# Norms by token halves: channel sums as products with ones, root and inverse on all partitions

### What is the reference?

```python
def rmsnorm(x, g):
    y = x * lax.rsqrt(jnp.mean(jnp.square(x), axis=-1, keepdims=True) + NORM_EPS)
    return y * g

for l in range(DEPTH):                                   # 2
    sh1, sc1, g1, sh2, sc2, g2 = adaln(c, ada_w[l], ada_b[l])
    h = rmsnorm(x, norm1_g[l]) * (1.0 + sc1) + sh1
    ...                                                  # four mixers on h @ w_in, merged with gates
    x = x + g1 * (merged @ w_o)
    h2 = rmsnorm(x, norm2_g[l]) * (1.0 + sc2) + sh2
    a, b = jnp.split(h2 @ w_ffn_in, 2, axis=-1)
    x = x + g2 * ((jax.nn.silu(a) * b) @ w_ffn_out)
y = rmsnorm(x, final_norm_g)
```

### Which lines change?

The sums are made with a full block of ones as the stationary operand, so that every partition gets the sum of each token; the root and the inverse are then taken on 128 x 640 values, in two halves of 320 tokens, into rms, which is the tile of an earlier square, and the scaling reads rms instead of PSUM. The transposes are gone. The last output chunk ahead of a norm is multiplied by token halves, so that its first half is done before its second, and residual and square follow by halves; only the first norm keeps its squares whole. In the second norm of a layer ScalarE's copy of a weight row, which stood ahead of the last square, now stands behind it. The three loads of the last modulation weights are issued from ScalarE's queue ahead of the output map instead of from SyncE's queue between its weight rows.

```diff
+        rms = sqt[0]
...
-                sy.wait_ge(lin[1], gate0(l) + N_GATE)
-                last_group = {4: (sm, ld_m, 0), 5: (smc, ld_m2, 4), 6: (smc3, ld_m2, 7)}
...
-                    if c in last_group:
-                        t, ready, first = last_group[c]
-                        n, first = t.shape[1], 8 * (AG_E + AG_L - 1) + first
-                        sy.dma_start(t[:], adb[l, first:first + n].rearrange("c p k -> p c k")).then_inc(ready, 16)
...
+                if c == KD - 1:
+                    for h in range(2):
+                        for k in range(KD):
+                            act, w = BR if k < M_BR else H, slot_unit(WO_SLOT[c % 3], k)
+                            for i, (wi, ai) in enumerate(((0, 0), (0, 1), (1, 0))):
+                                mm = pe.matmul(lp[c % 2][:, h, 0:TH], w[wi], act[:, ai, k, h * TH:(h + 1) * TH],
+                                               start=k == 0 and i == 0, stop=k == KD - 1 and i == 2)
+                        mm.then_inc(o_done if h else half_done, 1)
+                    return
...
             def norm_sum(n):
...
-                for t in range(TILES):
-                    pe.matmul(ss[0][:, 0, t:t + 1], sqacc[:, t * P:(t + 1) * P], ones[:, 0:1], start=(t == 0), stop=False)
-                pe.wait_ge(sq, n * SQ + SQ)
-                for t in range(TILES):
-                    mm = pe.matmul(ss[0][:, 0, t:t + 1], sqt[1][:, t * P:(t + 1) * P], ones[:, 0:1], start=False,
-                                   stop=(t == TILES - 1))
-                mm.then_inc(nsum, 1)
-
-            def norm_spread(n):
-
-
-                pe.wait_ge(inverse, n + 1)
-                for t in range(TILES):
-                    mm = pe.transpose(sflat[0][:, t * P:(t + 1) * P], rt[:, t:t + 1].to_broadcast([P, P]), ident)
-                mm.then_inc(nbc, 1)
+                for h in range(2):
+                    pe.matmul(ss[0][:, h, 0:TH], ones, sqacc[:, h * TH:(h + 1) * TH], start=True, stop=False)
+                for h in range(2):
+                    if h == 0 and n:
+                        pe.wait_ge(sq_half, n)
+                    else:
+                        pe.wait_ge(sq, n * SQ + SQ)
+                    pe.matmul(ss[0][:, h, 0:TH], ones, sqt[1][:, h * TH:(h + 1) * TH], start=False, stop=True).then_inc(nsum, 1)
...
             def root(n):
 
-                act.wait_ge(nsum, n)
-                act.activation(rt, ss[0][:, 0, 0:TILES], ACT.Sqrt, bias=epst, scale=1.0 / DM).then_inc(nrt, 1)
+                for h in range(2):
+                    act.wait_ge(nsum, 2 * (n - 1) + h + 1)
+                    act.activation(rms[:, h * TH:(h + 1) * TH], ss[0][:, h, 0:TH], ACT.Sqrt, bias=epst, scale=1.0 / DM)\
+                        .then_inc(nrt, 1)
...
+                def last_squares(made, n):
+                    k = KD - 1
+                    act.wait_ge(x_half, n)
+                    act.wait_ge(sqs, n * SQS + k - 1)
+                    act.activation(sqt[k % 2][:, 0:TH], x[:, k, 0:TH], ACT.Square).then_inc(sq_half, 1)
+                    act.wait_ge(x_made, made)
+                    act.activation(sqt[k % 2][:, TH:T], x[:, k, TH:T], ACT.Square).then_inc(sq, 1)
+
                 root_table()
+                for t, ready, first in ((sm, ld_m, 0), (smc, ld_m2, 4), (smc3, ld_m2, 7)):
+                    n, first = t.shape[1], 8 * (AG_E + AG_L - 1) + first
+                    act.dma_start(t[:], adb[l, first:first + n].rearrange("c p k -> p c k")).then_inc(ready, 16)
                 for c in range(KD):
                     if c == KD - 1:
+                        last_squares(l * PER_X + KD, 2 * l + 1)
                         plain_hi(l, 1, 0)
+                        continue
                     squares(l * PER_X + c + 1, 2 * l + 1, c)
...
             def rstd_of(n):
 
-                ve.wait_ge(nrt, n)
-                ve.reciprocal(rt, rt).then_inc(inverse, 1)
-                ve.wait_ge(nbc, n)
+                for h in range(2):
+                    ve.wait_ge(nrt, 2 * (n - 1) + h + 1)
+                    ve.reciprocal(rms[:, h * TH:(h + 1) * TH], rms[:, h * TH:(h + 1) * TH]).then_inc(inverse, 1)
+                ve.wait_ge(inverse, 2 * n)
...
-                                                    in1=sflat[0][:, a:b], op0=ALU.mult, op1=ALU.mult)
+                                                    in1=rms[:, a:b], op0=ALU.mult, op1=ALU.mult)
...
+            def residual(banks, k, gate, halves_done=None, done=None):
 
                 for a, b, c in ((0, NCTX, 0), (NCTX, TH, 1), (TH, T, 1)):
+                    if done is not None and a in (0, TH):
+                        ve.wait_ge(*(done if a else halves_done))
...
+                    if done is not None and b == TH:
+                        m.then_inc(x_half, 1)
                 m.then_inc(x_made, 1)
```

More of the change, by code:

```diff
@@ L379, in build @@
         epst, nsg = st[:, 6:7], st[:, 8:10]
-        rt = st[:, 12:12 + TILES]
         xs = nc.dram_tensor("xs", (P, KD, T), F32, kind="Internal").ap()
@@ L424, in build @@
         inverse = sem("inverse")
-        nbc = sem("nbc")
         cond_ready = sem("cond_ready")
@@ L450, in build @@
         x_made = sem("x_made")
+        half_done, x_half, sq_half = sem("half_done"), sem("x_half"), sem("sq_half")
         h_made, t_made, t_hi, t_lo = sem("h_made"), sem("t_made"), sem("t_hi"), sem("t_lo")
@@ L1043, in outward, with halves_in_turn @@
                 n, last = GROUPS[g], fast(l, g, GROUPS[g] - 1)
+                def halves_in_turn(c):
+                    w = short[OUT_SLOT[c % 3]][n]
+                    for h in range(2):
+                        for k in range(n):
+                            for i, (wi, ai) in enumerate(((0, 0), (0, 1), (1, 0))):
+                                mm = pe.matmul(ps[:, OUT_BANKS[c % 2][h], 0:TH], w[:, wi, k * P:(k + 1) * P],
+                                               hidden_tile(k)[:, ai, h * TH:(h + 1) * TH],
+                                               start=k == 0 and i == 0, stop=k == n - 1 and i == 2)
+                        mm.then_inc(o_done if h else half_done, 1)
                 def steps(c, kk):
@@ L1072, in outward @@
                     pe.wait_ge(x_made, x_done(l, g, c - 2))
-                    steps(c, range(n))
+                    if c == KD - 1 and g == NG - 1:
+                        halves_in_turn(c)
+                    else:
+                        steps(c, range(n))
             def fill(l, p, place):
@@ L1286, in _ @@
                     early_quad(lp[0], 1)
-                    norm_spread(0)
                     turn_group(1, MODS_EARLY)
@@ L1292, in _ @@
                     norm_sum(2 * l)
-                    norm_spread(2 * l)
                     quad_in(1)
@@ L1376, in _ @@
                 norm_sum(2 * l + 1)
-                norm_spread(2 * l + 1)
                 quad_in(1, 2)
@@ L1410, in _ @@
             norm_sum(2 * L)
-            norm_spread(2 * L)
         @block.scalar
@@ L1817, in _ @@
                     if end:
-                        squares(x_done(l, g, KD - 1), 2 * l + 2, KD - 1)
+                        last_squares(x_done(l, g, KD - 1), 2 * l + 2)
             root(2 * L + 1)
@@ L2032, in gains @@
                 ve.wait_ge(mods, n)
-            def residual(banks, k, gate):
+            def residual(banks, k, gate, halves_done=None, done=None):
                 for a, b, c in ((0, NCTX, 0), (NCTX, TH, 1), (TH, T, 1)):
+                    if done is not None and a in (0, TH):
+                        ve.wait_ge(*(done if a else halves_done))
                     h = a // TH
@@ L2040, in residual @@
                                                 op0=ALU.mult, op1=ALU.add)
+                    if done is not None and b == TH:
+                        m.then_inc(x_half, 1)
                 m.then_inc(x_made, 1)
             def map_residual(l, c):
-                ve.wait_ge(o_done, l * PER_ITEM + c + 1)
-                residual((lp[c % 2][:, 0, :], lp[c % 2][:, 1, :]), c, 16)
-            def out_residual(l, g, c):
-                ve.wait_ge(o_done, out_item(l, g, c) + 1)
-                residual([ps[:, b, :] for b in OUT_BANKS[c % 2]], c, 40)
+                banks, done = (lp[c % 2][:, 0, :], lp[c % 2][:, 1, :]), (o_done, l * PER_ITEM + c + 1)
+                if c == KD - 1:
+                    residual(banks, c, 16, (half_done, 2 * l + 1), done)
+                else:
+                    ve.wait_ge(*done)
+                    residual(banks, c, 16)
+            def out_residual(l, g, c):
+                banks, done = [ps[:, b, :] for b in OUT_BANKS[c % 2]], (o_done, out_item(l, g, c) + 1)
+                if c == KD - 1 and g == NG - 1:
+                    residual(banks, c, 40, (half_done, 2 * l + 2), done)
+                else:
+                    ve.wait_ge(*done)
+                    residual(banks, c, 40)
             def channels(ap):
@@ L2503, in _ @@
             for k in range(KD):
```

(2 more changed lines are left out.)

### Where does the old version spend its time?

The page is one execution under the profiler, slowest core; times in us unless marked ns, Lnnn a source line. Parts: engine busy times, 40 slices in busy tenths (PEclk is TensorE's granted clock), DMA queues, the critical chain, the costliest instruction groups (busy, mean ns, idle before and its releaser), DMA issues. The chain is left out here.

```text
span 2161.7 us, 35591 instructions
## 1 busy us (share of the span) xinstructions
PE 2109.6 (98%) x14809; PEld 1990.9 (92%) x14809; DVE 1369.6 (63%) x2200; ACT 803.9 (37%) x1228; POOL 233.4 (11%) x124
## 2 busy tenths in 40 slices
PE   8999999999999999999999999999999999999997
PEld 7988887888998999999989988888899899999997
DVE  5765655665448777777767275566644684857575
ACT  4223444443326333233332244444433442423242
POOL 0000000000002142314100000000000030514140
PEclk9999999999999999999999999999999999999999
DMA  6742321112341332322446233111134122232222
GB/s 257 282 170 82 127 82 41 58 50 74 108 167 59 118 119 80 126 92 105 150 160 222 73 119 114 55 50 50 50 110 159 69 74 84 78 98 71 76 84 74
DMA packets 75056, 227.86 MB, mean 105 GB/s; under 512 B 7440, under 2 KB 15248, under 8 KB 74768
## 3 DMA queue, kind: packets, MB, share of 16 engines
q1 hardware_dynamic: 74896, 225.59, 30.3%
HBM read 217.57 MB, written 6.55 MB: 104 GB/s over the span
## 5 line engine op out<-in xcount | busy, mean ns | idle before, releaser
L866 PE MATMUL ps<-H,wr 128*128 128x320 f32 x4128 | 660.2, 314 | 6.2 <-ACT tmp L1572 3.6
L866 PEld LDWEIGHTS ps<-H,wr 128*128 128x128 f32 x4128 | 610.2, 189 | 32.0 <-issue 22.7
L979 PE MATMUL ps<-HF,slot 128*128 128x320 f32 x3360 | 495.2, 309 | 0.2
L979 PEld LDWEIGHTS ps<-HF,slot 128*128 128x128 f32 x3360 | 493.0, 188 | 1.2 <-DVE two L1953 0.8
L1052 PE MATMUL ps<-G,short 128*128 128x320 f32 x2112 | 311.8, 309 | 0.0
L1052 PEld LDWEIGHTS ps<-G,short 128*128 128x128 f32 x2112 | 310.1, 188 | 0.8 <-issue 0.8
L1832 POOL TENSOR_TENSOR ws<-ws 128x1024 f32<-128x1024 f32 x40 | 102.3, 2559 | 1822.3 <-DMA ws<-wff 1577.7
L1929 DVE TENSOR_TENSOR slot<-ws,slot 128x1024 fp32r<-128x1024 f32 (+1 forms) x160 | 222.4, 1393 | 31.7 <-ACT slot L1479 30.4
L1479 ACT ACTIVATE slot<-ws 128x1024 fp32r<-128x1024 f32 (+1 forms) x160 | 151.2, 950 | 237.5 <-PE ps L979 134.3
L2038 DVE SCALAR_TENSOR_TENSOR x<-ps,mod,x 128x128 f32<-128x128 f32 (+2 forms) x240 | 90.6, 433 | 145.1 <-PE ps L1052 102.2
L1903 DVE TENSOR_TENSOR wr<-wst,wr 128x1280 fp32r<-128x1280 f32 (+2 forms) x96 | 138.3, 1442 | 69.2 <-ACT wr L1436 69.0
(11 more groups left out here) (196 smaller groups left out, 2272.5 us busy)
## 6 DMA issues: line engine op xcount, KB each, us to landing
ws<-wff SPq DMA_DIRECT2D x88, 512.0 KB, 4.3
wst<-wgu SPq DMA_DIRECT2D x64, 640.0 KB, 3.9
sm<-adb SPq DMA_DIRECT2D x20, 1024.0 KB, 6.9
wst<-win SPq DMA_DIRECT2D x24, 512.0 KB, 5.0
ws<-wfa SPq DMA_DIRECT2D x32, 384.0 KB, 3.3
bt<-bias SPq DMA_DIRECT2D x32, 320.0 KB, 3.4
ws<-wfb SPq DMA_DIRECT2D x32, 320.0 KB, 3.1
adae<-adb SPq DMA_DIRECT2D x8, 1024.0 KB, 15.3
```

The costliest lines, as they stand in the source:

```text
L866: mm = pe.matmul(out[:, h, 0:TH], w[wi], act[:, ai, k, h * TH:(h + 1) * TH], start=first and i == 0, stop=last and i == 2)
L979: mm = pe.matmul(product_bank(n), slot[w][:, wi, at_:at_ + P], HF[:, form, ai, k, :], start=k == 0 and i == 0, stop=k == HK - 1 and i == 2)
```

### What were the times without the change?

| what | value |
|---|---|
| median of 3 runs | 2165.72 us |
| the profiled execution: its own time, its span | 2163.51 us, 2161.7 us |
| busy share of TensorE, VectorE, ScalarE, GpSimd | 98%, 63%, 37%, 11% |
| second norm of layer 1, 1706.2 to 1727.3 us: granted TensorE clock | 0.84 |
| in that norm: square of the last chunk (ScalarE, 640 columns) | 0.74 us |
| in that norm: ScalarE's copy of a weight row, from 1706.28 us | 1.06 us |
| first norm: inverse at 22.86 us, VectorE's next work at | 27.10 us |
| TensorE's waits for the last square, four norms together | 4.0 us |

### Faster or slower?

Change in run time: +0.34%.

The changed kernel takes 2173.24 us (median of 6 runs, 2172.07 to 2174.03), the kernel before 2165.62 us in the same comparison (6 runs): ratio 1.0034, 95% interval [1.0023, 1.0046]. It is slower by 7.6 us. The profiled execution took 2172.07 us, its span is 2170.1 us.

What follows compares the result with a forecast made beforehand. It took one dependent chain at the four later norms, not TensorE's throughput, as the bound. Terms 2 x 1.4 + 2 x 2.8 = 8.4 us slower; forecast 2174.5 us, range 2170 to 2181.

Steps and rivals of the forecast that it cites:

- the slope from two short inverses: VectorE's inverse at the norms: 5.9 ns a column, so about 2.0 us for 320 columns, 4.1 us for two halves.
- The way out that it named: Later norms: long inverses stream near one column a cycle, each norm gains about 1 us, 2162 us; faster by over 0.2%: 0.06.
- Second norm of a layer: Weight row's copy and subtraction delay the inverses to near 3.3 us and scaling to near 7.4, 2.8 us later each.
- Scaling from on-chip memory instead of PSUM: VectorE's scaling at the norms: reading its scale from on-chip memory instead of the accumulator counted as nothing.
- First norm of layer 1: Same order as the last norm: scaling begins 6.1 us or a little more behind the product, 1.4 us later.
- Last norm: Scaling begins 2.0 + 4.1 = 6.1 us or a little more behind the product, 1.4 us later than before.
- The first norm: The kernel's first norm: its inverses fit into idle time; no term in the sum.
- A low-clock stretch of TensorE behind longer pauses: Behind the norms: longer pauses of TensorE may add such a stretch; no size given.

### Why was the prediction right?

The prediction said slower, by 8.4 us, because an inverse taken on 320 columns is long; 7.6 us were measured, 2165.62 to 2173.24 us. Its time of 2174.5 us is 0.4 us more than its sum gives, and no term stands for that.

The main cause is that inverse. On 5 columns it took 0.19 us, on 320 it takes 2.12, and two of them stand in the chain of each of the four later norms: 4.16 us in place of an inverse and a spread that took about 1 us. With inverses of 5 columns and all else of the change in place (the norm's inverse left out) the first norm of layer 1 and the last norm, where GpSimd rests, got 4.4 and 3.4 us shorter than in the changed kernel, and the kernel took 2162.5 us. Added to the kernel before, two long inverses a norm cost 20.6 us; by the profiles 17.9 us of the growth lie in the four later norms.

The other parts of the change, halves, sums by ones and early squares, save time, and the inverse gives back more than they save. As they stand they save little: 2162.5 us against 2165.1, with an interval that all but reaches the kernel before (ratio 0.9979 to 0.9998). With GpSimd's sums of the feed-forward weights held back until the second norm's chunks are split, the kernel took 2157.1 us, 8.3 us under the kernel before. What the hold alone would give the kernel before was not run; that kernel loses 0.68 and 0.23 us to GpSimd in its second norms, so an estimate is 0.9 us in all.

The step that carried it: the prediction took the slope from two short inverses, 5 columns in 190 ns and 20 in 278, 5.9 ns a column, and read 2.0 us for 320. Measured are 2.12 us, 6.1 ns for each column more. The way out that it named, that long inverses might stream near one column a cycle and the kernel reach 2162 us, did not come true. The Trainium skill, page "VectorE: DVE Perf Modes", section "First, the fixed hardware budget", says that the inverse is a divide with a repeat count of 8. An estimate from that, 8 cycles a column at the page's 0.96 GHz, would be 2.7 us; the trace shows 2.12, and the measurement decides.

The terms of the sum:
- Second norm of a layer, 2.8 us forecast each: 2.94 and 3.31 measured. The start of the scaling moved by 2.76 us in both, from 4.6 to 7.37 us behind the last residual piece, as forecast. That the whole is so near is in part luck: two terms that the prediction did not have, both from GpSimd, pull against each other. The scaling got 0.84 us longer (next point), and the kernel before lost 0.68 us in layer 0 and 0.23 in layer 1, where a VectorE subtraction with two operands in on-chip memory met GpSimd's sums; the changed kernel does not lose that. 2.76 + 0.84 - 0.68 is 2.92 us, 2.76 + 0.84 - 0.23 is 3.37.
- Scaling from on-chip memory instead of PSUM, counted as nothing: wrong beside GpSimd. The first four scalings there took 2.76 us instead of 1.92, as the first met GpSimd's last sum. With the short inverse they started earlier, met all three sums and took 5.83 and 6.15 us; with the sums held back 1.94. So the second norms have two ends side by side: taking away the inverse alone gave 0.2 and 1.0 us there, taking away both 4.1 and 3.6. This also hid a gain of order: with a weight row's copy and subtraction moved behind root and first scaling, scaling began 1.0 us earlier and the kernel still took 2173.1 us; with the sums held back as well 2171.3. The Trainium skill, page "SBUF — State Buffer", section "SBUF: two separate sides", says that a VectorE instruction with two inputs there and a GpSimd instruction that reads there shut each other out for a whole instruction. The trace agrees: the scaling with two such inputs stretched, and neither the scaling from PSUM (1.92 us) nor the inverse with its one input (4.16 us) did while GpSimd ran.
- First norm of layer 1, 1.4 us forecast: 0.62 measured. The new chain was forecast at 6.1 us or a little more and is 6.50. The old one was mis-sized: the prediction took the 4.7 us of the last norm for it, and it was 5.92 us in the profile, since TensorE's granted clock was 0.50 there, at the lower of its two levels, and ten records of sums took 1.90 us instead of 1.28 and the spread 1.33 instead of 0.76.
- Last norm, 1.4 us forecast: 1.56 measured. Scaling begins 6.45 us behind the last residual piece instead of 4.69, 1.76 us later, as the first inverse begins at 2.25 us where the estimate had 2.0; behind the scaling some 0.2 us come back until the end of the span.
- The first norm, forecast free: the time to the second norm is the same within 0.03 us; VectorE stood idle for 4.06 us behind its inverse there in the kernel before.
- A low-clock stretch of TensorE behind longer pauses, named as a possible extra: it was there, with a granted clock of 0.62 over 5.2 us behind the second norm of layer 1, but no time came back without it. Products with ones in the pause brought that clock to 1.00 and the kernel took 2172.9 us. Behind a norm VectorE's chunks set the pace: in layer 0 the last of them was split 24.43 us behind the last residual piece with the low clock and 24.52 with the full one.

By the two profiles the difference is 8.4 us, just as the sum has it. That agreement is luck: the first norm of layer 1 fell 0.8 us short, and the other three came 0.1 to 0.5 us over.

What stays open is why the clock fell in the old first norm of layer 1, which one profile shows, and what holding back the sums alone would give.

### What carries over to other kernels?

An operation that is cheap on a few columns must be priced by its slope before it is spread over all of them: two rows of different width give it. Before an operand moves from PSUM to on-chip memory, look at what GpSimd does in that stretch; an instruction that now reads two operands there can stand still for as long as GpSimd runs. When a chain has two ends side by side, removing one shows almost nothing (0.2 and 1.0 us here, against 4.1 and 3.6 for both), and only the timeline of that experiment tells that the theory still holds.

### What was not expected of the hardware?

Four scalings with two inputs in on-chip memory took 5.83 us beside 5.3 us of GpSimd's sums (2.45, 1.26 and 1.60), and 1.94 us without them. With one of the two inputs in PSUM four such scalings took 1.92 us beside the same sums. In the kernel before, VectorE's first subtraction of the second norm in layer 0 was caught in the same way, 1.50 us instead of 0.82. An inverse of 320 columns ran its 2.1 us beside GpSimd unchanged.
